# Reordering the head of a decoder layer: own gate groups first, w_out's first weights in X, sums ahead of the scan

**Profiler page.** The page is one execution under the profiler, slowest core; times in us unless marked ns, Lnnn a source line. Parts: engine busy times, 40 slices in busy tenths (PEclk is TensorE's granted clock), DMA queues, the critical chain, the costliest instruction groups (busy, mean ns, idle before and its releaser), DMA issues.

```text
span 2985.8 us, 34274 instructions; the slowest of 8 cores (2972.3 to 2985.8 us)
## 1 busy us (share of the span) xinstructions
PE 2837.4 (95%) x13504; PEld 1316.2 (44%) x13504; DVE 1074.2 (36%) x1334; ACT 795.3 (27%) x990; POOL 174.1 (6%) x264
## 2 busy tenths in 40 slices
PE   5898996999999999999999997999999999999997
PEld 1355553444444444444444443444444444444443
DVE  3656575387402001001017666578211011011025
ACT  3666655032320210210210453031410210210203
POOL 1000000000000000000000000000000000000005
PEclk9999998999999999999999998999999999999998
DMA  9899979756744434434455844467644434434432
GB/s 142 135 155 170 161 133 154 221 127 129 139 87 85 85 57 85 85 61 80 86 94 146 156 72 132 119 149 143 131 73 83 76 68 85 83 59 88 81 57 113
DMA packets 130733, 327.42 MB, mean 110 GB/s; under 512 B 89488, under 2 KB 89744, under 8 KB 95760
## 3 DMA queue, kind: packets, MB, share of 16 engines
q0 software_dynamic: 35136, 249.64, 47.2%
q1 hardware_dynamic: 95440, 75.59, 8.9%
HBM read 511.92 MB, written 25.17 MB: 180 GB/s over the span
## 4 chain that ended last, share of the span: by engine, by line
PE 83%; DMA 10%; DVE 4%; issue 2%; ACT 1%; POOLq 0%; DVEq 0%; POOL 0%; SPq 0%; ACTq 0%
PE pd L609 35%; PE pd L688 30%; PE pd L453 12%; DMA RG<-wall 8%; PE pd L665 3%; PE pd L633 2%; DVE A L941 2%; DMA X<-B 1%; PE pd L499 1%; DVE A L944 1%; DMA RG<-xk 1%; PE pd L517 0%; DMA H<-wall 0%; PE pd L512 0%; DVE st L1077 0%
## 5 line engine op out<-in xcount | busy, mean ns | idle before, releaser
L609 PE MATMUL pd<-RG,H 128*128 128x512 bf16 x5376 | 1167.8, 380 | 18.1 <-DVE A L941 11.2
L688 PE MATMUL pd<-X,RG 128*128 128x512 bf16 x4096 | 885.4, 379 | 0.7 <-DMA X<-B 0.7
L609 PEld LDWEIGHTS pd<-RG,H 128*128 128x128 bf16 x5376 | 526.7, 98 | 657.3 <-issue 26.9
L688 PEld LDWEIGHTS pd<-X,RG 128*128 128x128 bf16 x4096 | 400.6, 98 | 484.3 <-issue 1.7
L944 DVE TENSOR_TENSOR A<-A,pd 128x512 f32<-128x512 f32 x192 | 131.7, 686 | 1094.5 <-PE pd L609 1094.4
L745 ACT ACTIVATE pd<-pd 128x1024 f32<-128x1024 f32 (+1 forms) x152 | 132.8, 874 | 1237.7 <-PE pd L688 1237.7
L941 DVE SCALAR_TENSOR_TENSOR A<-A,pd 128x512 f32<-128x512 f32 x192 | 130.5, 680 | 422.3 <-PE pd L609 372.5
L453 PE MATMUL pd<-X,RG 128*128 128x512 bf16 x1024 | 228.3, 384 | 18.3 <-DMA RG<-wall 18.3
L1181 POOL DMA_DIRECT2D RG<-wall x196 | 104.3, 532 | 2373.8 <-PE pd L609 1014.6
L453 PEld LDWEIGHTS pd<-X,RG 128*128 128x128 bf16 x1024 | 101.0, 99 | 143.5 <-issue 25.9
L745 ACT ACTIVATE H<-pd 128x1024 bf16<-128x1024 f32 (+1 forms) x168 | 151.5, 902 | 47.4 <-PE pd L453 33.3
(11 more groups left out here) (92 smaller groups left out, 1310.0 us busy)
## 6 DMA issues: line engine op xcount, KB each, us to landing
RG<-wall POOLq DMA_DIRECT2D x192, 1024.0 KB, 9.9
A<-xtok SPq DMA_DIRECT2D x16, 1024.0 KB, 13.2
RG<-lnp SPq DMA_DIRECT2D x12, 1024.0 KB, 8.3
H<-wall POOLq DMA_DIRECT2D x11, 1024.0 KB, 18.6
X<-xpk POOLq DMA_DIRECT2D x8, 1024.0 KB, 15.6
RG<-m_s POOLq DMA_DIRECT2D x8, 1024.0 KB, 9.0
RG<-v_s POOLq DMA_DIRECT2D x8, 1024.0 KB, 7.9
out_tok<-A SPq DMA_DIRECT2D x8, 1024.0 KB, 5.6
```

The costliest lines, as they stand in the source:

```text
L609: ins = e.matmul(bank(b), lhsT=lhs(n), rhs=w[:, k * 512:(k + 1) * 512], start=(n == 0), stop=(n == nk_each * len(blocks) - 1))
L688: ins = e.matmul(bank(b), lhsT=s[:, k * 256 + o:k * 256 + o + 128], rhs=Xv[:, k, half * 512:(half + 1) * 512], start=(k == 0), stop=(k == ...
```

**Old kernel.**

| | us |
|---|---|
| timed runs, three | 2983.58, 3187.2, 3248.43 (median 3187.2) |
| profiled execution, its own time | 2987.3 |
| span of the slowest core (of 2972.3 to 2985.8) | 2985.8 |
| TensorE (PE) busy | 2837.4 (95%) |
| VectorE (DVE) busy | 1074.2 (36%) |
| ScalarE (ACT) busy | 795.3 (27%) |
| GpSimd (POOL) busy | 174.1 (6%) |
| mean granted clock of TensorE, share of full | 0.981 |

**Reference program.**

```python
def layer(x, mem, ...):                       # x (4, 4096, 2048), mem (4, 256, 2048)
    proj = x @ w_in                           # 2048 -> 1024 pool | 1024 lru | 1024 gate
    y_pool = multiscale_pool(u_pool, ...)     # windows 2/4/8/16: mean minus token, 256x256 map per group, scale
    c = causal_depthwise_conv(u_lru, ...)     # width 4
    r, i = sigmoid(c @ w_a + b_a), sigmoid(c @ w_x + b_x)     # 8 heads of 128
    a = exp(-8 * r * softplus(-lam))
    h = scan(a, sqrt(1 - a * a) * (i * c))    # h[t] = a[t] * h[t-1] + b[t], along the sequence
    y = concat([y_pool, h * gelu(u_gate)]) @ w_out
    x = layer_norm(alpha * x + y)
    x = layer_norm(alpha * x + attention(x, mem, w_q, w_k, w_v, w_o))     # 4 heads, 256 memory tokens
    return layer_norm(alpha * x + square(relu(x @ w_ff1)) @ w_ff2)        # hidden 8192
```

**Modification.** The program opens with the own tokens' gate groups 0 to 3, which share two weight blocks and run by quarters of the tokens as these land; before, they were fill of steps 3 to 6, and the prefix's first two projections opened. Gate groups 4 to 7 stay at step 7, where X changes to the other half of the preceding tokens. The kv groups start at step 2 and are spread anew; the reload of X stands ahead of kv 8 and not kv 1. In the last step, `LAST_FIRST` puts the gate products ahead of kv 30 and 31 (pass 0), or behind one gate group and ahead of another and the last map (pass 1). The first four blocks of w_out go to X (slots 12 to 15): two when the last sums are done, two when the last map is. VectorE does the sums of a pool group one step later in its loop, but ahead of the scan. In pass 1 pool groups come earlier and gate groups later. The last tile of tokens is normalised by VectorE alone and stored in two halves.

```diff
--- before.py
+++ after.py
@@ -55,31 +55,34 @@
 
 
 FILL0 = {s: [] for s in range(24)}
-for _s in range(4):
-    FILL0[3 + _s] = [("gate", _s)]
 FILL0[7] = [("gate", _j) for _j in range(4, 8)]
-for _s, _lo, _hi in [(8 + _i, 2 * _i, 2 * _i + 2) for _i in range(8)] + [(16, 16, 18), (17, 18, 19), (18, 19, 21), (19, 21, 22),
-                     (20, 22, 24), (21, 24, 26), (22, 26, 29), (23, 29, 32)]:
+for _s, _lo, _hi in ((2, 0, 1), (3, 1, 2), (4, 2, 3), (5, 3, 5), (6, 5, 7), (8, 7, 8), (9, 8, 10), (10, 10, 11), (11, 11, 13),
+                     (12, 13, 14), (13, 14, 16), (14, 16, 17), (15, 17, 18), (16, 18, 19), (17, 19, 20), (18, 20, 22),
+                     (19, 22, 23), (20, 23, 25), (21, 25, 28), (22, 28, 30), (23, 30, 32)):
     FILL0[_s] = kvs(_lo, _hi)
-for _s, _c in ((16, 0), (17, 1), (17, 2), (18, 3), (19, 4), (19, 5), (20, 6), (21, 7)):
+for _s, _c in ((16, 0), (16, 1), (17, 2), (18, 3), (19, 4), (19, 5), (20, 6), (20, 7)):
     FILL0[_s].append(("pool", _c))
 for _s, _g in ((20, 0), (21, 1), (22, 2), (22, 3)):
     FILL0[_s].append(("map", _g))
-FILL1 = {0: [("gate", 2)], 1: [("gate", 3)], 2: [("gate", 4), ("gate", 5)], 3: [("gate", 6), ("gate", 7)],
-         4: [("pool", 0), ("pool", 1)], 5: [("pool", 2), ("map", 0), ("pool", 3)],
-         6: [("pool", 4), ("map", 1), ("pool", 5)], 7: [("pool", 6), ("map", 2), ("pool", 7), ("map", 3)]}
+FILL1 = {0: [("gate", 1), ("pool", 0)], 1: [("gate", 2), ("pool", 1)], 2: [("pool", 2), ("pool", 3)],
+         3: [("gate", 3), ("pool", 4), ("map", 0)], 4: [("gate", 4), ("pool", 5), ("map", 1)], 5: [("gate", 5), ("pool", 6)],
+         6: [("pool", 7), ("map", 2)], 7: [("gate", 6), ("gate", 7), ("map", 3)]}
+
+LAST_FIRST = (0, 1)
 
 
 def mixer_order(p):
 
 
-    order = [("proj", 0)] if p == 0 else [("proj", 24), ("gate", 0), ("gate", 1)]
+
+    order = [("gate", j) for j in range(4)] + [("proj", 0)] if p == 0 else [("proj", 24), ("gate", 0)]
     for s in range(NSTEP[p]):
         after = [("proj", G0[p] + s + 1)] if s + 1 < NSTEP[p] else []
         if (p, s) != (0, 7):
             order += after
-        order += (FILL0, FILL1)[p][s]
-        order.append(("gates", G0[p] + s))
+        fill = (FILL0, FILL1)[p][s]
+        n = LAST_FIRST[p] if s == NSTEP[p] - 1 else len(fill)
+        order += fill[:n] + [("gates", G0[p] + s)] + fill[n:]
         if (p, s) == (0, 7):
             order += after
     return order
@@ -223,7 +226,9 @@
             return H[:, 12288 + 1024 * (i % 2):13312 + 1024 * (i % 2)]
 
         def slot(s):
-            return RG[:, 4096 * s:4096 * (s + 1)] if s < 8 else H[:, 4096 * (s - 8):4096 * (s - 7)]
+
+            home, first = (RG, 0) if s < 8 else (H, 8) if s < 12 else (X, 12)
+            return home[:, 4096 * (s - first):4096 * (s - first + 1)]
 
         def xft(t):
             return A[:, 2048 * t:2048 * (t + 1)]
@@ -271,7 +276,7 @@
 
         g_n = sig("g_n")
 
-        d_ring = {i: sig(f"d_ring{i}") for i in (0, 1, 2, 3, 4, 5, 8, 9)}
+        d_ring = {i: sig(f"d_ring{i}") for i in (0, 1, 2, 3, 4, 5, 8, 9, 12, 13, 14, 15)}
         d_xt = [sig(f"d_xt{i}") for i in range(8)]
         d_ot = [sig(f"d_ot{i}") for i in range(8)]
         d_stg = [sig(f"d_stg{i}") for i in range(2)]
@@ -339,6 +344,10 @@
                 del _in[8], _in[9]
                 _in[4] = _in[5] = "D"
                 LAST["D"] = D_ENDS
+            if name[:2] == ("out", 0) and name[2] < 2:
+                SLOT[name] = (14, 15, 12, 13)[2 * name[2] + name[3]]
+                BEFORE[name] = ("sums", "maps")[name[2]]
+                continue
             s = min((s for s in _in if s < 8 or LAST[name] < H_ENDS[s]), key=lambda s: (LAST.get(_in[s], 0), s))
             SLOT[name] = s
             BEFORE[name] = _in[s]
@@ -520,6 +529,23 @@
                     ins.then_inc(*m_kv.up(i, n))
                 m_kv.val["end", i] = m_kv.val[i, 1]
 
+            def first_gates():
+
+                for j in range(4):
+                    BANKS["gin", 0, j] = next_pair(a_gelu, 0, j)
+                for q in range(4):
+                    e.wait_ge(*d_own[q].at("w"))
+                    for j in range(4):
+                        w = slot(SLOT["gate", 0, j // 2])
+                        o = (j % 2) * 128
+                        for k in range(4 * q, 4 * q + 4):
+                            for tt in range(2):
+                                ins = e.matmul(bank(BANKS["gin", 0, j] + tt), lhsT=w[:, k * 256 + o:k * 256 + o + 128],
+                                               rhs=Dv[:, k, tt * 512:(tt + 1) * 512], start=(k == 0),
+                                               stop=(k == KC - 1))
+                        if q == 3:
+                            ins.then_inc(*m_gin.up(0, j))
+
             def first_projections():
 
                 w = slot(SLOT[lru_name(0)])
@@ -544,12 +570,8 @@
                 b = BANKS["gin", p, j] = next_pair(a_gelu, p, j)
                 o = (j % 2) * 128
                 src = (Dv, Xv)[p]
-
-                def own_wait(k):
-                    if k % 4 == 0:
-                        e.wait_ge(*d_own[k // 4].at("x"))
-                wide(b, lambda k: s[:, k * 256 + o:k * 256 + o + 128], lambda k: src[:, k, :], KC,
-                     own_wait if (p, j) == (0, 0) else None).then_inc(*m_gin.up(p, j))
+                wide(b, lambda k: s[:, k * 256 + o:k * 256 + o + 128], lambda k: src[:, k, :], KC).then_inc(
+                    *m_gin.up(p, j))
 
             def pool_in(p, cc):
                 name = ("pool", p, cc // 2)
@@ -580,8 +602,9 @@
 
             def mixer(p):
                 if p == 0:
+                    first_gates()
                     first_projections()
-                for u in MIXER[p][2:] if p == 0 else MIXER[p]:
+                for u in MIXER[p][6:] if p == 0 else MIXER[p]:
                     if u[0] == "proj":
                         proj_in(u[1])
                     elif u[0] == "gates":
@@ -932,8 +955,9 @@
                     for t in range(7):
                         rstd(2, p, t)
                 else:
-                    for t in range(8):
+                    for t in range(7):
                         last_scale(t)
+                    rstd(2, p, 7)
 
 
         def vector_program(e):
@@ -1058,11 +1082,11 @@
                     if (p, s) == (0, 8):
                         scan(7)
                     conv(G0[p] + s)
+                    for u in (FILL0, FILL1)[p][s - 1] if s else []:
+                        if u[0] == "pool":
+                            sums(p, u[1])
                     if s >= 1 and (p, s) != (0, 8):
                         scan(G0[p] + s - 1)
-                    for u in (FILL0, FILL1)[p][s]:
-                        if u[0] == "pool":
-                            sums(p, u[1])
                 scan(G0[p] + NSTEP[p] - 1)
 
             def add(key, cb, t, src, first):
@@ -1086,6 +1110,12 @@
                 stt(xft(t), xft(t), mv[:, t, 0:1], gb[0], ALU.subtract, ALU.mult).then_inc(*v_n.up("c", li, p, t))
                 e.wait_ge(*v_n.at("c", li, p, t))
                 e.wait_ge(*a_rs.at(li, p, t))
+                if (li, p, t) == (2, 1, 7):
+                    for h in range(2):
+                        x = xft(t)[:, h * 1024:(h + 1) * 1024]
+                        stt(x, x, rs[:, t:t + 1], gb[1][:, h * 1024:(h + 1) * 1024], ALU.mult, ALU.add).then_inc(
+                            *v_n.up(li, p, t, h))
+                    return
                 stt(xft(t), xft(t), rs[:, t:t + 1], gb[1], ALU.mult, ALU.add).then_inc(*v_n.up(li, p, t))
 
             def last_mean(t):
@@ -1163,10 +1193,10 @@
                             stats(2, p, cb, t, (2, p, r, cb, t))
                             if cb == 3 and p == 0:
                                 normalise(2, p, t)
+                            elif cb == 3 and t < 7:
+                                last_mean(t)
                             elif cb == 3:
-                                last_mean(t)
-                if p == 1:
-                    last_gain(7)
+                                normalise(2, p, t)
 
 
         def gpsimd_program(e):
@@ -1183,24 +1213,26 @@
             def quarter(t, q):
                 return t[:, q * 4096:(q + 1) * 4096]
 
+            for q in range(4):
+                load(quarter(RG[:, 16384:32768], q), quarter(xk[0], q), d_own[q], "x")
+                for b in range(2):
+                    load(slot(SLOT["gate", 0, b])[:, q * 1024:(q + 1) * 1024],
+                         source(("gate", 0, b))[:, q * 1024:(q + 1) * 1024], d_own[q], "w")
             for q in range(4):
                 load(quarter(X, q), quarter(xpk[0], q), d_first[q], "x")
                 load(slot(SLOT["lru", 0, 0])[:, q * 1024:(q + 1) * 1024],
                      source(("lru", 0, 0))[:, q * 1024:(q + 1) * 1024], d_first[q], "w")
             load(wa[:].rearrange("p h j -> p (h j)"), w_a, d_wg, "a")
             load(wx[:].rearrange("p h j -> p (h j)"), w_x, d_wg, "x")
```

(24 more changed lines are left out.)

**Effect.** The edit saved 0.83% of the run time.

The changed kernel takes 2960.6 us (median of four, 2957.67 to 2962.76). The ratio to the kernel before is 0.9917 (95% interval 0.9903 to 0.9931): faster by 0.8%, within 2%. The forecast was 2925 us, range 2900 to 2960. Some executions of these kernels, like the two near 3200 us of the kernel before, had a lower granted clock on one die or both, and all times and ratios here leave them out.

What follows compares the result with a forecast made beforehand. TensorE was busy for 95% of the span, so only its waits and slow matmuls could shrink, with loads bounding the start. Gains of 14 + 25 + 21 = 60 us from 2984 gave 2924, taken as 2925 us, range 2900 to 2960.

Steps and rivals of the forecast that it cites:

- Start: Opening, bound by loads: own tokens' quarters feed more matmuls and later weight waits shrink; net gain 14 us.
- a quarter of own tokens with two quarter blocks is a fifth larger, 10 us: Opening loads: such a quarter arrives every 10 us, against 8.4 us before, but feeds 32 matmuls instead of 16.
- 10 us of work less 2 us of delay: Opening: proj 2 starts near 88 us, against 86 us, with some 47 matmuls more behind it, 10 us of work.
- 5 us of later waits: After the opening: loads no longer pause between 100 and 145 us, so 5 us of later weight waits go.
- the reload of X is taken off: First mixer: X's reload stands behind further blocks and may cost a few us, set against the opening's gain.
- End of the first mixer: Wait for w_out's fourth block: 20 us of 23.2, 3 of slow matmuls, 2 at the third column block; 25 us.
- In X the blocks need not wait for D and the last kv slots: First mixer's end: w_out's blocks, placed in X, are freed from those waits; part of the expected 20 us.
- gate products ahead of kv 30 and 31 bring the last scan forward: First mixer's last step: gates(23) placed first moves the last scan forward; part of the expected 20 us.
- Second mixer: Last map's 17.3 us wait for sums behind a scan goes, with 4 us of slow matmuls: 21 us.
- Tail: End of the kernel: gain of 0 to 1 us, not counted in the 60 us sum.
- The other side, a loss to 3000 us,: Until 400 us loads fall behind, X's reload stalls 30 us, w_out comes late: 3000 us; no separate chance given.

**Why the prediction was wrong.**

The change gained 24 to 28 us (27.6 us in the mean of the cores in the profiles, 0.8% by the ratio) where 60 us were forecast. The main cause: in the first mixer the loads decide, and the change did little for when they are issued; the first mixer with its projection gave 7.4 us of a forecast 39 us. With six loads allowed under way in the opening instead of three, the changed kernel took 2952.0 us instead of 2960.6 us; with the later blocks of w_out held back until one store had landed, it took 2951.1 and 2952.3 us. Both edits leave the bytes as they are. The two were not run together.

**Start: forecast 14 us, 0 at the mixer's end (497.5 before, 497.9 us after).** The failed step was "a quarter of own tokens with two quarter blocks is a fifth larger, 10 us". It scaled the old spacing of 8.4 us by bytes. But GpSimd waits before each load until the third-last has landed, by a count that covers its whole quarter; with two loads a quarter the next token load was already under way, with three it was not. The spacing was 13.4 us with idle DMA engines in between, and the third projection group (proj 2) came at 103.2 us and not at 88 us. The bytes were scaled rightly: with six loads under way a quarter took 10 us and the gate products ahead of proj 2 began at 89.1 us. Two smaller slips stand beside it: 56 and not 47 matmuls more were done by then, and the forecast's own terms (10 us of work less 2 us of delay, and 5 us of later waits) make 13 us before the reload of X is taken off. The later part was seen rightly: between 230 and 450 us TensorE had no wait left, where the kernel before waited 8.6 us between 258 and 293 us, and the reload of X cost 4.6 us. With the old opening and kv schedule put back, the last map products before the final step start at 474.1 us instead of 477.4 us with 3.66 us more of products to come, so the move is worth nothing up to there. The scores then start 7.3 us later than in the changed kernel, after a wait of 9.07 us that comes of the old schedule meeting the new order of the last step.

**End of the first mixer: forecast 25 us, measured 7.7 us (from the mixer's last group to the scores, 136.7 to 129.0 us).** "In X the blocks need not wait for D and the last kv slots" was true of the space and false of the queue: two blocks stood behind the load of kv 31, two behind the last map and the limit of three loads, and the fourth was issued at 492.95 us instead of 498.64 us. The wait shrank from 21.4 to 9.4 us in the mean, and 4.3 us of the 12.0 us were given back within the projection, because the residual tokens (added to the projection as its banks are emptied) came too late. All but the first of their loads stood behind a store of 30.0 us, slowed by weights that TensorE needed only from 577 us on; the prediction had no term for them. Issuing the first w_out blocks earlier shortened the wait by another 4.0 us and gave 2.6 us up to the scores; holding the late ones back cut the store to about 8 us and gave 7.8 us. The claim that gate products ahead of kv 30 and 31 bring the last scan forward and so help was wrong in its use: with this order reversed, the start of the scores on cores 0 to 3 changed by 0.6 us.

**Second mixer: forecast 21 us, measured 14.5 us.** The mechanism was right: with sums ahead of the scan the wait of 17.3 us and the slow matmuls of the map behind it are gone. The term missed what stands in its place: TensorE now waits 8.9 us at the projection where it waited 4.0 us. The profile names no releaser. The program waits there for the copy of the last map, which ScalarE makes after the last scan's functions and the last gelu and ends at 1821.97 us, 1.45 us before the projection starts (timeline of ScalarE, changed kernel):

```profile
1811.35 1.28 ACT L768 ACT_TABLE_LOAD   x1
1812.65 2.37 ACT L768 ACTIVATE A<-A,dpar 128x1024 f32<-128x1024 f32 x2
1815.10 1.28 ACT L768 ACT_TABLE_LOAD   x1
1816.39 1.06 ACT L768 ACTIVATE A<-A 128x1024 f32<-128x1024 f32 x1
1817.46 1.28 ACT L768 ACT_TABLE_LOAD   x1
1818.76 1.02 ACT L768 ACTIVATE H<-pd 128x1024 bf16<-128x1024 f32 x1
1819.68 2.29 ACT L768 ACTIVATE H<-pd,dpar,ppar 128x1024 bf16<-128x1024 f32 x2
```

No run put the second pass's order back alone, so this account rests on the traces; with the old opening and schedule the stretch was 1192.7 us too.

**Tail: forecast 0 to 1 us, measured 6.8 us.** The prediction gave this term no reason and left it out of its sum. GpSimd's last add lasts 5.5 us for both halves. With the tail put back the last stretch took 131.3 us against 124.6 us. Of the 6.8 us, 4.8 us are the meeting of the engines at the end: 5.0 us of waiting when GpSimd does the last add, 0.2 us when VectorE does. This gain was not foreseen.

**The other side, a loss to 3000 us,** named the right stretch (loads fall behind, w_out late again) and far too large a loss; the reload of X stalled TensorE by 4.6 us, not 30 us.

**What to carry to other kernels.**

Before counting how long a load takes by its bytes, read the rule by which loads are issued: regrouping them can empty the pipe. Free space for a buffer gains no more than the time by which its load also moves up in the queue (5.7 us here). Where the DMA engines are busy throughout, a load that is not needed yet delays one that is; order loads and stores by deadline. For every wait that is removed, look for the next one to end at the same place (ScalarE's last chain, the residual tokens) and take only the difference.

**What the runs showed of the hardware.**

- A 512 KB store on SyncE's queue took 30.0 us while GpSimd's weight loads ran, and about 8 us with the later ones held back until it had landed. The Trainium skill, "DMA: Bandwidth & Descriptors", section "Issuing engines are not separate DMA queues", says that DMAs started by the scalar, sync or gpsimd engine end up on the same 16 DMA engines and interleave. The two traces agree, 30.0 us against about 8 us: a second queue gave the store no lane of its own.
- A program whose last work is on GpSimd waited 5.0 us for the engines' meeting at its end, one whose last work is on VectorE 0.2 us; the profile names the queue, not the reason.
- VectorE's 128x2048 pass in the tail from 2949.27 us took 4.18 us while GpSimd worked on the previous tile (until 2951.30 us), against a mean of 2.35 us for the other 40 of its kind. That contention is inferred from the overlap and was not tested apart.
- In two profiled executions of kernels with the new opening two of the eight cores kept a granted clock of 0.75 to 0.82 from 100 to 200 us, between its two levels of full (2.4 GHz) and half (1.2 GHz), after the gaps of the opening. They ended the first mixer 16 and 18 us after the mean of the other six in one execution, 6 and 14 us in the other. What picks these cores stays open.
